# Waiting for each tile's match table in turn instead of for all five, in the expert search of a product-key layer

## The diff under test

GpSimd's wait for the five tables moves into its loop over the tiles: for tile t it waits until t + 1 tables of the head are written. Nothing else differs; the instructions, their sizes and their order on every engine are the same.

```diff
                 pool.wait_ge(number_step, (i + 1) * NUMBER_STEPS)
-                pool.wait_ge(found, i * TILES + TILES)
                 for t in range(TILES):
+                    pool.wait_ge(found, i * TILES + (t + 1))
                     pool.tensor_tensor(hit[:, t], place[:, t], eid[:, t, :].unsqueeze(1).broadcast_to([P, TOP, CAND]), ALU.mult).then_inc(valued, 1)
                     pool.wait_ge(valued, i * TILES + (t + 1))
                     pool.tensor_tensor(hit[:, t, :, 0:CAND // 2], hit[:, t, :, 0:CAND // 2], hit[:, t, :, CAND // 2:CAND], ALU.add).then_inc(folded, 1)
```

## The computation

```python
q = (hf @ w_q).reshape(T, PEER_HEADS, 2, PEER_HALF)          # 8 heads
s1 = jnp.einsum('thd,hkd->thk', q[:, :, 0], sub_keys[:, 0])
s2 = jnp.einsum('thd,hkd->thk', q[:, :, 1], sub_keys[:, 1])
v1, i1 = lax.top_k(s1, PEER_TOPK)                            # 16 of 128
v2, i2 = lax.top_k(s2, PEER_TOPK)
cand = (v1[..., :, None] + v2[..., None, :]).reshape(T, PEER_HEADS, PEER_TOPK * PEER_TOPK)
sc, ci = lax.top_k(cand, PEER_TOPK)                          # 16 of the candidates
e = (jnp.take_along_axis(i1, ci // PEER_TOPK, axis=-1) * N_KEYS
     + jnp.take_along_axis(i2, ci % PEER_TOPK, axis=-1))     # the expert numbers
g = jax.nn.softmax(sc.astype(jnp.float32), axis=-1).astype(h.dtype)
# out = sum over the chosen experts of gelu(x . u_tab[e]) * g * v_tab[e]
```

## Where the time went without the edit

| | us |
|---|---|
| median of three runs | 2017.18 |
| lowest and highest | 2008.91, 2017.2 |
| the profiled execution's own time | 2008.91 |
| its span in the profile | 2007.1 |
| PE / VectorE / ScalarE / GpSimd busy | 1812.3 / 1593.5 / 773.1 / 698.2 |
| GpSimd's multiply (L1225), 40 times: busy, idle before it | 68.6, 85.0 |
| GpSimd's fold (L1227), 40 times: busy | 36.1 |

### One profiled run, no edit

How to read it: one execution, slowest core, us unless ns; L and a number is a source line. 1 busy time by engine, 2 the same in 40 slices (tenths; PEclk the granted TensorE clock), 3 DMA queues, 4 the chain that set the end, 5 groups by cost and what they waited for, 6 DMA issues and landing times.

```text
span 2007.1 us, 28291 instructions
## 1 busy us (share of the span) xinstructions
PE 1812.3 (90%) x8980; PEld 1446.2 (72%) x8980; DVE 1593.5 (79%) x3199; ACT 773.1 (39%) x1591; POOL 698.2 (35%) x615
## 2 busy tenths in 40 slices
PE   7999778898988637776999999999999999999998
PEld 4565445454545426666899999999999999999886
DVE  0299444303699978875999999999999999999998
ACT  1211134302000109993444444444444444444443
POOL 0000000000255568882444444444444444444442
PEclk9999779898998769998999999999999999999998
DMA  7212212011110014678999999999999999999996
GB/s 266 92 53 88 91 54 73 24 63 42 53 53 31 31 42 122 175 249 294 403 401 409 392 411 396 409 394 409 406 402 395 411 397 408 388 412 393 408 388 216
DMA packets 128618, 509.01 MB, mean 254 GB/s; under 512 B 8496, under 2 KB 63408, under 8 KB 79024
## 3 DMA queue, kind: packets, MB, share of 16 engines
q0 software_dynamic: 36864, 268.45, 33.2%
q1 hardware_dynamic: 91408, 239.69, 32.3%
q10 hardware_dynamic: 288, 0.13, 0.0%
HBM read 480.32 MB, written 27.92 MB: 253 GB/s over the span
## 4 chain that ended last, share of the span: by engine, by line
DVE 30%; PE 21%; DMA 20%; issue 19%; ACT 5%; POOL 3%; DVEq 1%; POOLq 0%; SPq 0%; ACTq 0%
DMA slab<-table,ixr 18%; PE psum L362 11%; DVE slab L1166 8%; DVE ulo L1136 4%; PE psum L350 3%; PE psum L363 3%; DVE slab L1158 2%; DVE vlo L1145 2%; DVE slab L1153 2%; ACT slab L762 1%; POOL slab L1264 1%; DVE wlo L1141 1%; DMA slab<-wblk 1%; DVE slab L1080 1%; POOL slab L1242 1%
## 5 line engine op out<-in xcount | busy, mean ns | idle before, releaser
L1242 POOL DMA_INDIRECT slab<-table,ixr x256 | 426.8, 1667 | 631.6 <-DVE slab L1166 586.5
L599 PE MATMUL psum<-hhi,uhi 128*128 128x384 f32 x1024 | 345.5, 337 | 17.6 <-DVE ulo L1136 16.6
L599 PE MATMUL psum<-hhi,ulo 128*128 128x384 f32 x1024 | 344.5, 336 | 0.0
L599 PE MATMUL psum<-hlo,uhi 128*128 128x384 f32 x1024 | 344.0, 336 | 0.0
L1166 DVE SCALAR_TENSOR_TENSOR slab<-slab,cf 128x1024 f32<-128x1024 f32 x256 | 328.7, 1284 | 14.7
L362 PE MATMUL psum<-slab 128*128 128x512 f32 x624 | 328.4, 609 | 12.4 <-ACT slab L645 10.9
L1158 DVE SCALAR_TENSOR_TENSOR slab<-slab,h2tok 128x1024 f32<-128x1024 f32 x256 | 312.6, 1221 | 25.7 <-DMA slab<-table,ixr 25.5
L613 PE MATMUL psum<-vhi,wlo 128*128 128x512 f32 x768 | 301.4, 392 | 0.0
L613 PE MATMUL psum<-vlo,whi 128*128 128x512 f32 x768 | 301.0, 392 | 0.0
L613 PE MATMUL psum<-vhi,whi 128*128 128x512 f32 x768 | 298.7, 389 | 0.4 <-issue 0.4
L363 PEld LDWEIGHTS psum<-slab 128*128 128x128 f32 x624 | 120.9, 194 | 154.4 <-issue 154.4
(11 more groups left out here) (167 smaller groups left out, 2720.9 us busy)
## 6 DMA issues: line engine op xcount, KB each, us to landing
slab<-ublk SPq DMA_DIRECT2D x64, 1024.0 KB, 8.8
slab<-vtab SPq DMA_DIRECT2D x64, 1024.0 KB, 8.9
slab<-wblk SPq DMA_DIRECT2D x90, 512.0 KB, 3.6
g_dram<-slab SPq DMA_DIRECT2D x12, 2048.0 KB, 9.0
slab<-g_dram SPq DMA_DIRECT2D x32, 768.0 KB, 9.4
slab<-table,ixr POOLq DMA_INDIRECT x256, 9.9
x<-x_in SPq DMA_DIRECT2D x1, 2560.0 KB, 10.7
y_out<-x SPq DMA_DIRECT2D x5, 512.0 KB, 3.5
```

The source lines that it names most:

```text
L599: last = pe.matmul(psum[:, b, 0:ND], w[:, c, :], m[:, c, :], start=(m_ == 0), stop=(m_ == 3 * DC - 1))
L1242: pool.indirect_dma_start(out=rows[:, sl % GR, :], out_offset=None, in_=table, in_offset=bass.IndirectOffsetOnAxis(ap=ixr[:, half, sl % 8: ...
```

## A guess before measuring

VectorE was taken to bound the search, with GpSimd on the path only in the eighth head; no work changes, so 0 to 3.6 us come off the end, most likely under 1. Forecast 2015 us, range 2007 to 2034.

## On the chip

The kernel now needs 1.2% more time.

The changed kernel takes 2038.15 us (median of six runs, 2035.54 to 2039.28); the kernel before, in six runs beside it, takes 2013.17 us. The ratio is 1.0124, with a 95% interval of 1.0104 to 1.0142: 25 us slower.

A forecast was written before the change was run, and what follows sets the result against it.

The forecast's parts named there:

- VectorE bounds the first seven heads, and an earlier start of GpSimd is worth nothing there.: First seven heads: GpSimd's last fold ends at 719.53 us, VectorE comes to the sums at 720.48, waiting 0.46 for itself.
- In the eighth head at most 3.6 us can be won, most likely under 1 us.: Eighth head: VectorE waits 2.00 us for GpSimd's last fold; GpSimd could start near 730.2 instead of 733.87 us.
- The tables hold GpSimd up until the fifth is written, because they follow each other without a gap.: Eighth head: two-input tables should delay GpSimd as `hlo` did (multiply 4.68 us against 1.64), leaving hardly any gain.
- The strongest way to a slower time: a multiply, a fold and a multiply between the tables, 4.2 us a head and 33 us in all, to about 2050 us.: Eight heads' tables: waiting GpSimd gets its turn between two tables and makes VectorE wait, 1.64 + 0.90 + 1.64 us.
- all slower outcomes together: Whole kernel: slower by over 0.5%, chance 0.22; within 0.5% had 0.70, faster by over 0.5% 0.08.
- a wrong name: The prediction cited section "Port rules" for a lock that the instruction starting first keeps to its end.

## Looking back

### Why the prediction was wrong

The main cause of the 25 us (2013.17 to 2038.15 us, ratio 1.0124) is that VectorE's match tables, five instructions of 0.98 us in each of eight heads, are held by GpSimd's multiplies and folds, which with the earlier start run between them. Both engines' instructions take two operands from SBUF. A head's five tables took 8.2 us instead of 4.6, and 8 x 3.6 = 28.8 us is what their busy time grew by, 36.8 to 65.6 us; the eighth head gave part of it back.

- *VectorE bounds the first seven heads, and an earlier start of GpSimd is worth nothing there.* Right. After the change GpSimd finished its head at 619.29 us and VectorE came to the sums at 624.75; GpSimd idled 5.32 us. Each microsecond that VectorE lost there went to the end: a head took 30.87 us instead of 27.26.
- *In the eighth head at most 3.6 us can be won, most likely under 1 us.* Right in size, by luck: from the head's first table to its last sum it took 19.83 us instead of 20.66, 0.83 us less. The prediction came to a small gain with GpSimd held until the fifth table was written; in fact GpSimd had two multiplies and a fold behind it by then, and VectorE paid for them, 3.6 us at the tables and 0.70 us at the instruction behind them, which makes the tile `hlo` (4.05 us instead of 3.35).
- *The tables hold GpSimd up until the fifth is written, because they follow each other without a gap.* This is the step that failed. GpSimd was held only to the end of the one table in progress, 0.68 us, and then had its turn, while the next table waited: 0.99, 0.98, 2.43, 1.69 and 2.43 us for the five. The step was drawn from one long VectorE instruction (`hlo`, 3.35 us), beside which a multiply took 4.68 us instead of 1.64. One instruction shows that GpSimd waits for its end; it says nothing on who goes next when VectorE has a queue of them.
- *The strongest way to a slower time: a multiply, a fold and a multiply between the tables, 4.2 us a head and 33 us in all, to about 2050 us.* This is what happened; all slower outcomes together had been given a chance of 0.22 only. The order was as described; the price was 3.6 us a head, since an instruction that waits loses somewhat less than the other lasts (1.44 us for a multiply of 1.64, 0.71 for a fold of 0.90), and the eighth head gave back part, so that 25 us remained. The range ended at 2034 us, below the measured 2038.15.

The runs bear the cause out one part at a time. With the same waits in the loop, but all for five tables, the kernel took 2015.13 us (ratio 1.0006, interval 0.9993 to 1.0019), so the waits themselves cost nothing. With a start after three tables, only the fifth table was held, by 1.44 us; the head's tables took 6.04 us and the kernel 2024.11 us (ratio 1.0041), 10.6 us of loss by the medians instead of 25. With the old start and two added multiplies that read other data, the tables took 7.67 us, the search 24.6 us more than before and the kernel 2042.43 us (ratio 1.0113), so it does not take GpSimd reading what VectorE writes; part of that kernel's time, about 11 us in its profiled run, was lost behind the search and is not explained. With the old start and four added memsets, which only write, the tables stayed at 4.60 us and the kernel took 2016.18 us (ratio 1.0009, interval 0.9994 to 1.0025).

The Trainium skill, "SBUF — State Buffer", section "Who interferes with whom", says that a VectorE instruction with two SBUF inputs contends with a GpSimd instruction that reads SBUF and not with one that only writes; the added multiplies (tables 7.67 us) and the added memsets (4.60 us) agree. The one-input comparisons of the last section read too, yet did not hold VectorE. The section "SBUF: two separate sides" of that page (the prediction gave the section a wrong name) says that the one that starts first keeps the shared pair for its whole instruction; the held table of 2.43 us agrees.

For the start after three tables 10.7 us of loss were expected, and the medians differ by 10.6; but from the search's first table to the matmul behind it the trace shows only 763.13 - 538.51 - 214.94 = 9.7 us. The eighth head's hold had been counted as a loss, though its net there is a small gain.

### What to carry to other kernels

Before a wait is loosened so that GpSimd may start beside VectorE, ask what both read at that moment: where VectorE runs two-input instructions back to back on the path that sets the end, each such GpSimd instruction let in between can cost nearly its own length (here 1.44 us for 1.64, 0.71 for 0.90). Ask also who waits for the earlier result; here nobody did in seven heads of eight, so the gain had nowhere to go and the loss went straight to the end. From one long instruction that held another engine up, conclude only who waited there, not who has the next turn.

### What the runs showed of the hardware that was not expected

Between the tables the two engines took strict turns in every stretch looked at: a waiting instruction went in at the end of the other engine's current one, even when the next of that engine was already queued (table, multiply, table, fold, table, multiply, table; and the two queued multiplies took 4.85 us, with a table between them).

Not every GpSimd instruction that reads does this. Later in the kernel before, GpSimd's one-input comparisons (L1264) run beside VectorE's two-input ones (L1129); from the view of each line:

```profile
L1129 DVE TENSOR_TENSOR slab<-con,e1T x96: 408/415/556, 756.7 to 899.0; 128x256 f32<-128x256 f32 x72, 128x384 f32<-128x384 f32 x24
```
```profile
L1264 POOL TENSOR_SCALAR slab<-con,e1T x168: 590/679/1042, 755.7 to 898.4; 128x128 f32<-128x128 f32 x168
```

None of these VectorE instructions lasts over 0.556 us, and in the timeline their two sizes take 0.41 and 0.55 us, while GpSimd's, all of one size, go from 0.590 to 1.042 us: what slowing there is falls on GpSimd. The holds of VectorE's two-input instructions shown here are all by GpSimd instructions with two tensor inputs; why the one-input form does not hold them was not tried.

And a GpSimd instruction that only writes can get in the way of another kind of VectorE instruction. Behind the last sum GpSimd clears 128x2048 twice while VectorE casts 128x640 from f32 to uint32 (`idxu`). In five of the six traces the cast took 0.84 us and the second memset 2.15; in the trace with the added memsets the cast took 2.58 us and the second memset 1.81. In all the cast started about 1.3 us after the first memset. What decides between the two outcomes is open.
